# Three layer norms of a decoder layer: another grouping of the passes, and another split of the last norm over the engines

## What was changed

All three norms compute (x - mean) * gain, and then times 1/std plus offset, so two passes where there were three; the first of them does not wait for the standard deviation. In the last norm the pass that adds the two halves also gives the row sums (`accum_out`); the negative mean comes from them by a one-column operation. ScalarE computes the squares of x - mean with their row sum, and the root from it. VectorE meanwhile does the centring pass from `xres` into `xadd`, so that ScalarE and VectorE both read `xres`. The scaling pass of a tile stands after the adding and centring of the next tile. GpSimd does nothing in the last norm, and the stores read `xadd`.

```diff
--- before.py
+++ after.py
@@ -438,7 +438,7 @@
     half_added = sem("half_added")
     base_ready, base_saved, w_ready = sem("base_ready"), sem("base_saved"), sem("w_ready")
     sum_in = [sem(f"sum_in{t}") for t in range(TT)]
-    normed, gained, fin_ready, out_saved = sem("normed"), sem("gained"), sem("fin_ready"), sem("out_saved")
+    mean_ready, centred, fin_ready, out_saved = (sem(n) for n in ("mean_ready", "centred", "fin_ready", "out_saved"))
 
     def stage_no(c, t):
         return STAGED.index((c, t))
@@ -497,7 +497,6 @@
         pr, q = divmod(group, TT)
         return (outp_done, OUTP.no("nsa", pr) + 1) if q == TT - 1 else (pv_done, (TT - 1) * pr + q + 1)
 
-    POOL_TILES = 2
     block = ctx.enter_context(nc.Block())
 
 
@@ -605,8 +604,8 @@
             sp.dma_start(xres[:, t, :], sum_dram[t * P:(t + 1) * P, :]).then_inc(sum_in[t], 16)
             sp.dma_start(xadd[:, t, :], sum_dram[T + t * P:T + (t + 1) * P, :]).then_inc(sum_in[t], 16)
         for t in range(TT):
-            sp.wait_ge(*((gained, t + 1) if t < POOL_TILES else (fin_ready, t - POOL_TILES + 1)))
-            sp.dma_start(out[t * P:(t + 1) * P, :], xres[:, t, :]).then_inc(out_saved, 16)
+            sp.wait_ge(fin_ready, t + 1)
+            sp.dma_start(out[t * P:(t + 1) * P, :], xadd[:, t, :]).then_inc(out_saved, 16)
         sp.wait_ge(out_saved, 16 * TT)
 
 
@@ -696,14 +695,6 @@
         scatter(1 - LAST % 2)
         for b in range(2):
             pool.wait_ge(gathered[b], n_last * 16 + 16 * ((LAST + 3 - b) // 2))
-
-        pool.wait_ge(ln_in[2], 32)
-        for t in range(POOL_TILES):
-            x = xres[:, t, :]
-            pool.wait_ge(normed, t + 1)
-            nc.gpsimd.tensor_tensor(x, x, lng3[:, 0, :], ALU.mult).then_inc(offset_turn, 1)
-            pool.wait_ge(offset_turn, t + 1)
-            nc.gpsimd.tensor_tensor(x, x, lng3[:, 1, :], ALU.add).then_inc(gained, 1)
 
 
     @block.tensor
@@ -1556,7 +1547,9 @@
                 one_step(Step(LAST + b, j, 2))
         y_half(Step(LAST, n_last, 2))
         for t in range(TT):
-            std_of(2, t)
+            act.wait_ge(mean_ready, t + 1)
+            link(nc.scalar.activation(ysb[t % 2][:, :], xres[:, t, :], ACT.Square, bias=mv[:, t, 0:1], accum_out=mv[:, t, 1:2]))
+            nc.scalar.activation(std[:, t:t + 1], mv[:, t, 1:2], ACT.Sqrt, bias=eps, scale=1.0 / D).then_inc(std_ready, 1)
 
 
     @block.vector
@@ -1795,25 +1788,16 @@
                 dve.sem_inc(proj_free[b], 1)
                 mark(V.bn_stats(stat[:, n, :], half))
             link()
-            norm_rows(which, t, lng)
-
-        def norm_rows(which, t, gains):
             x = xres[:, t, :]
             V.bn_aggr(mv[:, t, :], stat[:, 0:2, :].rearrange("p a b -> p (a b)")).then_inc(var_ready, 1)
+            dve.wait_ge(ln_in[which], 32)
+            dve.wait_ge(var_ready, TT * which + t + 1)
+            mark(V.scalar_tensor_tensor(out=x, in0=x, scalar=mv[:, t, 0:1], in1=lng[:, 0, :], op0=ALU.subtract, op1=ALU.mult))
             dve.wait_ge(std_ready, TT * which + t + 1)
-            dve.wait_ge(var_ready, TT * which + t + 1)
             link(V.reciprocal(rinv[:, 0, t:t + 1], std[:, t:t + 1]))
-            ins = V.tensor_scalar(x, x, mv[:, t, 0:1], rinv[:, 0, t:t + 1], ALU.subtract, ALU.mult)
-            if which == 2 and t < POOL_TILES:
-                ins.then_inc(normed, 1)
-                return
-            link(ins)
-            dve.wait_ge(ln_in[which], 32)
-            link(V.tensor_tensor(x, x, gains[:, 0, :], ALU.mult))
-            done = ln_ready if which < 2 else fin_ready
-            V.tensor_tensor(x, x, gains[:, 1, :], ALU.add).then_inc(done, 1)
-            if which < 2:
-                dve.wait_ge(done, TT * which + t + 1)
+            V.scalar_tensor_tensor(out=x, in0=x, scalar=rinv[:, 0, t:t + 1], in1=lng[:, 1, :], op0=ALU.mult, op1=ALU.add)\
+                .then_inc(ln_ready, 1)
+            dve.wait_ge(ln_ready, TT * which + t + 1)
 
         for t in range(TT):
             add_norm(0, "out", t)
@@ -2080,13 +2064,32 @@
         y_half(Step(LAST, last_n, 2))
 
 
+        def add_halves(t):
+
+            x = xres[:, t, :]
+            dve.wait_ge(sum_in[t], 32)
+            link(V.scalar_tensor_tensor(out=x, in0=x, scalar=1.0, in1=xadd[:, t, :], op0=ALU.mult, op1=ALU.add,
+                                        accum_out=rsum[:, 0, t:t + 1]))
+            V.tensor_scalar(mv[:, t, 0:1], rsum[:, 0, t:t + 1], -1.0 / D, None, ALU.mult).then_inc(mean_ready, 1)
+            dve.wait_ge(mean_ready, t + 1)
+            V.scalar_tensor_tensor(out=xadd[:, t, :], in0=x, scalar=mv[:, t, 0:1], in1=lng3[:, 0, :], op0=ALU.add, op1=ALU.mult)\
+                .then_inc(centred, 1)
+
+        def scale_rows(t):
+
+            y = xadd[:, t, :]
+            dve.wait_ge(std_ready, 2 * TT + t + 1)
+            link(V.reciprocal(rinv[:, 0, t:t + 1], std[:, t:t + 1]))
+            dve.wait_ge(centred, t + 1)
+            V.scalar_tensor_tensor(out=y, in0=y, scalar=rinv[:, 0, t:t + 1], in1=lng3[:, 1, :], op0=ALU.mult, op1=ALU.add)\
+                .then_inc(fin_ready, 1)
+
+        dve.wait_ge(ln_in[2], 32)
         for t in range(TT):
-            dve.wait_ge(sum_in[t], 32)
-            link(V.tensor_tensor(xres[:, t, :], xres[:, t, :], xadd[:, t, :], ALU.add))
-            for n in range(2):
-                mark(V.bn_stats(stat[:, n, :], xres[:, t, n * 512:(n + 1) * 512]))
-            link()
-            norm_rows(2, t, lng3)
+            add_halves(t)
+            if t >= 1:
+                scale_rows(t - 1)
+        scale_rows(TT - 1)
 
     ctx.close()
 
```

## What the kernel has to compute

```python
def layer_norm(x, g, b):
    xf = x.astype(jnp.float32)
    mu = xf.mean(-1, keepdims=True)
    var = jnp.square(xf - mu).mean(-1, keepdims=True)
    return ((xf - mu) * lax.rsqrt(var + LN_EPS) * g + b).astype(x.dtype)

x = layer_norm(DN_ALPHA * x + mix, ln1_g, ln1_b)
x = layer_norm(DN_ALPHA * x + memory_cross_attention(x, mem, w_xq, w_xkv, w_xo), ln2_g, ln2_b)
y = moe(x, w_router, router_bias, w_gate, w_up, w_down, ws_gate, ws_up, ws_down)
x = layer_norm(DN_ALPHA * x + y.astype(x.dtype), ln3_g, ln3_b)
```

## Where the time went without the edit

| | |
|---|---|
| median of 3 runs | 1372.43 us (1370.04 to 1375.41) |
| profiled execution, its own time | 1371.76 us |
| its span in the profile | 1369.9 us |
| TensorE (matmul) busy | 1221.0 us, 89% |
| VectorE busy | 448.1 us, 33% |
| ScalarE busy | 270.3 us, 20% |
| GpSimd busy | 152.9 us, 11% |
| chain that ended last | TensorE 72%, DMA 10%, VectorE 7% |

### One profiled run, no edit

The page is one execution under the profiler, slowest core; times in us unless marked ns, Lnnn a source line. Parts: engine busy times, 40 slices in busy tenths (PEclk is TensorE's granted clock), DMA queues, the critical chain, the costliest instruction groups (busy, mean ns, idle before and its releaser), DMA issues.

```text
span 1369.9 us, 14470 instructions
## 1 busy us (share of the span) xinstructions
PE 1221.0 (89%) x4800; PEld 621.9 (45%) x4800; DVE 448.1 (33%) x1454; ACT 270.3 (20%) x642; POOL 152.9 (11%) x125
## 2 busy tenths in 40 slices
PE   7999999999899999999959999897979898897950
PEld 3444556866644446455524444343434334343420
DVE  3200433256634003266413333222222323222216
ACT  2101223356610004123001111111111111111110
POOL 1000000000000000000012222121111212121113
PEclk9999999999999999999989999998999989899985
DMA  9212023610002542403489999999999999998634
GB/s 342 66 62 83 13 99 122 216 62 1 1 0 76 210 154 92 146 31 144 185 327 318 365 384 383 381 388 364 375 349 377 359 365 347 364 359 304 218 110 184
DMA packets 72194, 298.83 MB, mean 218 GB/s; under 512 B 10432, under 2 KB 17728, under 8 KB 47440
## 3 DMA queue, kind: packets, MB, share of 16 engines
q1 hardware_dynamic: 56240, 257.19, 48.5%
q0 software_dynamic: 15904, 41.01, 11.4%
HBM read 281.90 MB, written 33.03 MB: 230 GB/s over the span
## 4 chain that ended last, share of the span: by engine, by line
PE 72%; DMA 10%; DVE 7%; issue 5%; SPq 4%; ACT 3%; DVEq 0%; POOLq 0%; ACTq 0%
PE proj L1175 19%; PE proj L756 13%; PE outp L1183 9%; DMA wgu<-in_w_up 6%; PE proj L983 4%; PE proj L1006 4%; PE proj L1050 3%; PE tran L1159 3%; PE proj L859 2%; PE proj L1072 2%; PE proj L869 2%; SPq L512 2%; PE tran L726 2%; SPq L516 1%; DVE nmax L1783 1%
## 5 line engine op out<-in xcount | busy, mean ns | idle before, releaser
L1175 PE MATMUL proj<-wgu,xgT 128*64 128x512 f32 (+1 forms) x1024 | 346.6, 624 | 58.6 <-issue 50.3
L1175 PEld LDWEIGHTS proj<-wgu,xgT 128*64 128x64 f32 (+1 forms) x1024 | 134.5, 169 | 238.1 <-issue 237.5
L756 PE MATMUL proj<-ring,xT 128*128 128x512 f32 (+1 forms) x448 | 186.6, 572 | 3.6 <-DMA ring<-in_w_in 2.7
L1183 PE MATMUL outp<-wdown,eactT 128*64 128x512 f32 (+1 forms) x512 | 171.8, 599 | 1.9 <-ACT eactT L1542 1.9
L756 PEld LDWEIGHTS proj<-ring,xT 128*128 128x128 f32 x448 | 84.5, 193 | 91.7 <-issue 84.9
L2058 DVE TENSOR_TENSOR eact<-egate,proj 128x256 f32<-128x256 f32 x47 | 19.8, 421 | 291.2 <-ACT egate L1536 291.2
L1183 PEld LDWEIGHTS outp<-wdown,eactT 128*64 128x64 f32 (+1 forms) x512 | 62.0, 163 | 77.4 <-issue 74.4
L649 POOL DMA_INDIRECT xg<-x_rows,gidx x49 | 50.7, 1035 | 402.1 <-DVE snext L1956 255.4
L655 POOL DMA_INDIRECT sum_rows<-ysb,scur x47 | 76.0, 1617 | 174.6 <-DVE ysb L2046 63.4
L1536 ACT ACTIVATE egate<-proj 128x256 f32<-128x256 f32 x47 | 18.1, 384 | 370.0 <-PE proj L1175 370.0
L2046 DVE TENSOR_SCALAR ysb<-outp,wcur 128x512 f32<-128x512 f32 x47 | 35.3, 751 | 118.3 <-PE outp L1183 118.2
(11 more groups left out here) (289 smaller groups left out, 1255.7 us busy)
## 6 DMA issues: line engine op xcount, KB each, us to landing
wgu<-in_w_gate SPq DMA_DIRECT2D x64, 1024.0 KB, 13.3
wgu<-in_w_up SPq DMA_DIRECT2D x64, 1024.0 KB, 34.0
wdown<-in_w_down SPq DMA_DIRECT2D x64, 1024.0 KB, 34.2
ring<-in_w_in SPq DMA_DIRECT2D x5, 2048.0 KB, 16.1
ring<-in_w_xkv SPq DMA_DIRECT2D x4, 2048.0 KB, 8.1
ring<-in_w_out SPq DMA_DIRECT2D x2, 2048.0 KB, 13.8
ring<-in_w_xq SPq DMA_DIRECT2D x2, 2048.0 KB, 12.6
ring<-in_w_xo SPq DMA_DIRECT2D x2, 2048.0 KB, 8.7
```

The lines of the kernel that those rows point to most:

```text
L756: last = mm(pp[b][:, 0:W_COLS[c]], xT[:, k, t * P:(t + 1) * P], w[:, k, :], start=(k == 0), stop=(k == KD - 1))
L1175: last = mm(hps[rows, :], xgT[:, k, rows], gu[i % SLOTS][:, :, k, :], start=(k == 0), stop=(k == KD - 1))
L1183: last = mm(yps[m][rows, :], eactT[:, k, rows], wdown[i % SLOTS][:, k, m * 512:(m + 1) * 512], start=(k == 0), stop=(k == 1))
```

## Timing with the edit

The edit saved 0.71% of the run time.

| | before | after |
|---|---|---|
| median | 1370.86 us (6 runs) | 1360.97 us (6 runs, 1359.18 to 1363.20) |
| ratio to before | | 0.9929, 95% interval 0.9915 to 0.9943 |
| span of the profiled execution | 1369.9 us | 1357.2 us |
| first add of the last norm begins | 1341.27 us | 1337.16 us |
| from there to the end of VectorE's last pass | 25.56 us | 16.99 us |

A forecast was written before the change was run, and what follows sets the result against it. The prediction took VectorE's chain in the last norm, 25.6 us for four tiles, to set the end. Saving 25.6 - 17.4 - 0.7 - 0.3, about 7.2 us, gave 1365.2 us, 8 in 10 within 1362.0 to 1368.5.

The forecast's parts named there:

- only the last norm counts: First and second norms: put at 0 saved, since only the last norm lies on the path that sets the end.
- the term for VectorE's work: Last norm: three wide passes of about 1.25 us plus small instructions, about 4.35 us per tile, 17.4 for four.
- The wait for the second tile's data: Last norm, tile 1: the shorter chain meets its operand's transfer, which comes some 0.7 us late.
- The 0.3 us for stores that stand closer together: End of the last norm: the last stores stand closer together, which takes 0.3 us off the saving.
- The spread of the executions: Whole kernel: 8 in 10 within 1362.0 to 1368.5 us; the median before was said to be spread by some 5 us.
- The reason given for half of the gain: Last norm: about 4.1 us of VectorE's chain is interference from GpSimd's passes on the same tiles and goes with GpSimd's work.
- The strongest way to the other side: Last norm: ScalarE table reloads in each tile and a slower accumulating add hold VectorE back, leaving about 1371 us.

## Review

### Why the prediction was wrong

The prediction was 1365.2 us, between 1362.0 and 1368.5, from 7.2 us saved; 1360.97 us was measured, 9.9 us less than before.

The main cause of the measured outcome is that in the last norm, which nothing else covers, VectorE spends 17.0 us on the four tiles in place of 25.6. What lies outside this stretch is 1343.5 to 1345.3 us in all measurements but one, the second of the full change, which had 1348.1. The table shows for every kernel the stretch from the first add of the last norm to VectorE's last pass, in its trace, and its median; the last column is their difference.

| kernel | stretch, us | median, us | difference |
|---|---|---|---|
| before (6, 31 and 12 runs) | 25.6 | 1370.86, 1370.65, 1369.10 | 1345.3, 1345.1, 1343.5 |
| before, without GpSimd | 26.5 | 1370.87 | 1344.4 |
| before, first two norms changed | 25.6 | 1370.70 | 1345.1 |
| after, statistics on VectorE | 21.7 | 1366.48 | 1344.7 |
| after, four extra GpSimd passes | 24.8 | 1369.42 | 1344.7 |
| after, first two norms as before | 16.3 | 1361.06 | 1344.8 |
| after (6 and 7 runs) | 17.0, 16.6 | 1360.97, 1364.78 | 1344.0, 1348.1 |

Point by point:

- That only the last norm counts was right. With the first two norms alone changed the kernel took 1370.70 us against 1370.65, ratio 0.9998 (0.9985 to 1.0010).
- The step that failed is the term for VectorE's work: 4.35 us for a tile, 17.4 for four. It measured 4.05 us from one add to the next, and 16.3 for four tiles in the run that changed the last norm alone and had no wait in it. Of the missing 1.1 us the larger part is that a pass starts some 0.08 us before the one ahead of it is recorded as ended: a wide pass cost 1.15 or 1.20 us where 1.25 had been taken, 3.55 for three in place of 3.75. The three small instructions (accumulator read, negative mean, reciprocal) took 0.50 us together where 0.60 had been allowed.
- The wait for the second tile's data was forecast at 0.7 us. It was 0.63 in the trace of the kernel after, with 0.08 of overlap lost beside it, so 0.7. That such a wait comes at all is partly chance: in the second measurement of the full change it was 0.28 us, and with the last norm alone changed there was none. The 0.3 us for stores that stand closer together did not come: from VectorE's last pass to the end are 3.05 us, 3.07 before. Together the sum should have been 25.6 - 16.3 - 0.7 = 8.6, not 7.2 us.
- That term alone does not bring the time outside the range. Of the 4.2 us between 1365.2 and 1360.97, the terms of the sum are 1.4. Another 1.6 are the start: the forecast was laid about a median of three runs of before, 1372.43 us, which more runs put at 1370.65 to 1370.86. The last 1.3 (9.9 less 8.6) have no cause in the traces. They lie inside the interval of the first measurement, 0.9915 to 0.9943, which is 7.8 to 11.7 us, so the miss of the range was in part bad luck.
- The spread of the executions was set too small. Thirty-one executions of before went from 1366.84 to 1374.78 us. In the eight traces of all kernels the part from the first transposes of gathered rows to the last norm, whose program is the same in all, took from 661.4 to 670.8 us; it is 3.8 of the 4.1 us by which the traces of before and after differ ahead of the last norm, and it was shortest with the first two norms as before. The full change measured again took 1364.78 us against 1369.10: 4.3 us less in medians, and by its ratio of 0.9955 (0.9938 to 0.9973) 6.2 us, where the first measurement showed 9.9. 8.6 us of 1370.65 make a ratio of 0.9937, which the first interval holds and the second just misses. All 13 executions of the full change, which did not stand side by side, have a median of 1362.12 us, 8.5 below 1370.65. So the 8.6 us rest on the stretch in the traces, and the times agree with them only to within some us.
- The reason given for half of the gain was right in its mechanism and would have misled by itself. The prediction said that about 4.1 us of VectorE's chain was interference by GpSimd, in its passes on the same tiles, and goes with GpSimd's work. It does go, though the tiles had nothing to do with it: in the trace of before VectorE was held up in tile 2 while GpSimd was in tiles 0 and 1, and GpSimd passes over tiles of their own held VectorE up as much. But with GpSimd taken out and nothing else changed the kernel took 1370.87 us, ratio 1.0003: GpSimd had spared VectorE four passes of about 1.25 us, 5.0 us, for 4.1 us of interference, and the stretch grew from 25.6 to 26.5 us. The gain has two other parts. Two fused passes in place of three, the first of them beside the root on ScalarE, shortened the stretch from 26.5 to 21.7 us. Then the statistics of each tile, 1.3 us and 0.2 for joining them, were replaced by a row sum (0.08 us more than the add alone), a negative mean of 0.15 us and squares on ScalarE. This shortened it from 21.7 to 17.0.
- The strongest way to the other side, a reload of ScalarE's tables in each tile, did not come. One load of 1.28 us stood between squares and root of tile 0, none after it, and VectorE did not wait for it. "ScalarE: Activation LUTs" of the Trainium skill, in its section on table sets, says that functions are loaded in sets and that only a switch to another set costs a load; the trace agrees, as three squares and four roots alternated behind the one load without another.

### What to carry to other kernels

Work handed to GpSimd is not free to VectorE when both have wide passes with two tensor inputs: count what each such pass costs the other before counting what it takes off. At the end of a kernel, where nothing else runs, cut the number of passes on the busiest engine and give statistics to an idle one: the row sum comes with the add, the squares with an activation. And when a gain is half a per cent and executions of one kernel differ by 8 us, read it as the length of the stretch in the trace, and set the range for the time by the spread of runs.

### What the runs showed of the hardware

In wide passes with two tensor inputs GpSimd and VectorE took turns in whole instructions. With four GpSimd passes over tiles of their own put beside the kernel after, four VectorE passes with two tensor inputs took 2.93 to 3.39 us in place of 1.22 to 1.29, each ending 1.1 us after the GpSimd pass that it met; the stretch grew by 7.8 us. Two statistics instructions, with one tensor input, kept their 1.29 us together inside a GpSimd pass. "GPSIMD Engine Reference" of the Trainium skill states in its specifications that GpSimd shares its SBUF interfaces with VectorE and contends with instructions that have two SBUF inputs; the traces agree: the six VectorE passes that were held up, two in the kernel before and four in this run, all had two inputs.

On VectorE an add of 128x1024 f32 with the row sum took 1.22 us, as without it, and 0.08 us for reading the sum; a pass with a column scalar and two tensor inputs 1.285 us, against 1.225 for one without the scalar. A VectorE pass that needed no result of the one ahead began 0.08 us before that one's recorded end (1344.58 us, against 1343.38 + 1.285). ScalarE's squares of 128x1024 f32 with their row sum took 1.15 us and 0.19 for the read, beside a VectorE pass over the same tile that kept its 1.285 us.
